# A two-block transformer kernel with the input loaded first, the memory products inside the first mixer, and loads, weight parts and scaling moved at the seams

## The chip, the cores and the metric

The kernel runs on one core of a Trainium2 chip. The time is device microseconds (us) of one execution of the whole program; less is better. TensorE is called PE here, VectorE DVE, ScalarE ACT and SyncE SP. The clock of PE has two levels, 1.2 and 2.4 GHz; a granted clock of 1.00 in a profile row is the upper one.

## The reference

All arithmetic is float32, on 256 rows of 1024 columns. `first_block` has two layers: a differential attention mixer with a dense feed-forward, and a gated recurrent mixer (HGRN2) with an eight-expert feed-forward, then a norm. Two layers of a second block follow (attention over compressed, selected and sliding keys with a gated MLP, a feed-forward with a convolution, a gated embedding). What the change touches:

```
def rms_norm(x, g):
    y = x * rsqrt(mean(x * x, -1) + EPS) * g

def memory_attention(q_mem, mem, mem_norm_g, w_mem_kv):
    kv = rms_norm(mem, mem_norm_g) @ w_mem_kv          # 1024 -> 512: keys and values of 4 heads
    ...

# mixers 1 and 2 both read the same mem, each with its own gain and weights
x = x + diff_attention_mixer(rms_norm(x, a_norm_mix), mem, ...)   # q, k, v, q_mem = h @ w_in
x = x + dense_swiglu(rms_norm(x, dense_norm), ...)
x = x + hgrn2_mixer(rms_norm(x, b_norm_mix), mem, ...)
x = x + moe_swiglu(rms_norm(x, moe_norm), ...)
return rms_norm(x, final_norm)                          # input of the second block
```

The differential mixer subtracts two softmax maps, p0 - lambda p1, where lambda comes from four small vectors; the recurrent mixer has a bound made from logits.

## The kernel before

The program is written out engine by engine, without a scheduler: each engine executes its instructions in the order in which the code issues them, and semaphores tie them together. The residual `X` lies as 2 x 128 rows. A stage is a norm, a set of projections, the stage's own work, and an addition to `X`.

Weights come in 1 MB pieces, in the order of one plan, on SP's queue into a ring of four slots (`weight_ring`). ACT casts a piece to its high part (L121), DVE subtracts to make the low part (L131); three slots hold such parts. PE then multiplies in split form: high by high, high by low, low by high (L147 to L149), three matmuls for each 128x128 tile on 256 columns, 48 products for a piece. `W.scalar_high(c)` and `W.vector_low(c)` issue every cast or low up to piece c that is not issued yet, at the place in ACT's or DVE's order where they are called.

A norm is `norm_columns`: ACT squares and sums half of `X` (L411), DVE the other half (L429), DVE makes the mean (L364), ACT the root (L413), DVE the inverse (L366) and two diagonals (L435); PE multiplies 16 blocks of `X`, for two halves, with the diagonals, which scales and turns them (32 products, L403); ACT makes the high part with the gain (L420), DVE the low (L441). With `full`, DVE also writes the plain product (L445). With `busy`, PE runs products with no use (`keep_busy`, L378) while it waits.

At the start `constants_and_memory` loads mem and four constants, computes lambda and the bound, normalises mem, loads x and twelve tables, and projects mem with four split pieces. Then `differential_mixer` normalises x and projects it with ten pieces; three come first, the others one per step of a loop over attention maps: PE's scores(s) (L679), DVE's row maxima (L860), ACT's exponentials (L803), DVE's combination (L877), PE's turning of p(s) (L690). `HALVES` says which piece PE takes in which step, `AHEAD` which cast and low.

In the second block a layer begins with five loads issued by ACT (`second_layer`, L1989), its feed-forward with two (L2638, L2639). Behind the experts is a branch on the number of rows that an expert received, then `final_norm`: two squares on ACT (L355), root (L358), a scaled copy of each half (L360, L371), and the gain (L1953).

## Time and profile before

| | |
|---|---|
| median of 3 runs | 2525.55 us (2524.81 to 2530.07) |
| profiled execution, its own time | 2524.55 us |
| its span | 2523.2 us |
| PE busy | 2323.9 us, 92% |
| DVE busy | 1793.2 us, 71% |
| ACT busy | 1340.4 us, 53% |
| granted clock of PE over the run | 0.959 |

Start times are us from the span's start. The span begins with loading; the first mixer lasts to about 212, the dense feed-forward to 413, the recurrent mixer to 575, the experts to 1615, then two layers of the second block with their seams at about 1829, 2033, 2072, 2277 and 2486. A busy share of 92% is an average: around each norm PE is idle for some microseconds or runs filler, and these places have to be read by themselves.

### The profile page before, as it was taken

The page shows a single profiled execution, that of the slowest core. Times are in us where ns is not written, and L with a number is a line of the kernel's source. Part 1 is how long each engine was busy: PE and PEld are TensorE (multiplying, and loading weights), DVE is VectorE, ACT ScalarE, POOL GpSimd, SP SyncE. Part 2 cuts the span into 40 slices and gives each one's busy share as a digit, 9 for nine tenths or more (in the row PEclk, how much of TensorE's full clock was granted, in tenths as well). Part 3 has the DMA queues.
Part 4 walks back from the last instruction along what each step waited for, and adds up shares of the span by engine and source line. Part 5 has one row for each costly group of instructions (what it writes and reads, how often), then busy time and mean ns, then how long its engine had stood idle before and what let it go on. Part 6 is the DMA issues. An engine that isn't in the chain of part 4 may idle for free. (4 is left out here: it accounts for less than half of the span.)

```text
span 2523.2 us, 33202 instructions
## 1 busy us (share of the span) xinstructions
PE 2323.9 (92%) x13465; PEld 2030.8 (80%) x13466; DVE 1793.2 (71%) x2224; ACT 1340.4 (53%) x1454; POOL 0.2 (0%) x5
## 2 busy tenths in 40 slices
PE   2888999987999999999999999898799989879998
PEld 2877999976888888888888888687689978768997
DVE  3455556765898989898989898535488863538885
ACT  3453334544777777777777777435343343533333
POOL 0000000000000000000000000000000000000000
PEclk9899999998999999999999999898799998979999
DMA  5233554323998989898989899433045541404542
GB/s 188 105 113 114 187 184 151 133 84 123 346 377 335 369 343 369 341 368 343 369 343 368 344 360 374 168 117 134 34 163 188 196 166 68 150 34 149 198 172 79
DMA packets 78817, 551.80 MB, mean 219 GB/s; under 512 B 9835, under 2 KB 10633, under 8 KB 12485
## 3 DMA queue, kind: packets, MB, share of 16 engines
q1 hardware_dynamic: 74160, 540.05, 56.9%
q10 hardware_dynamic: 4500, 9.58, 1.1%
q8 instruction: 109, 1.79, 0.3%
q14 instruction: 48, 0.39, 0.0%
HBM read 548.54 MB, written 1.05 MB: 218 GB/s over the span
## 5 line engine op out<-in xcount | busy, mean ns | idle before, releaser
L131 DVE TENSOR_TENSOR weights_low<-weight_ring,weights_high 128x2048 fp32r<-128x2048 f32 x504 | 1152.1, 2291 | 289.9 <-ACT weights_high L121 277.1
L121 ACT CAST weights_high<-weight_ring 128x2048 fp32r<-128x2048 f32 x504 | 960.2, 1908 | 124.0 <-PE banks L149 112.1
L147 PE MATMUL banks<-weights_high,hidden_columns_high 128*128 128x512 f32 (+1 forms) x1592 | 582.9, 366 | 21.6 <-DVE weights_low L131 6.7
L149 PE MATMUL banks<-weights_high,hidden_columns_low 128*128 128x512 f32 (+1 forms) x1592 | 568.1, 357 | 0.0
L148 PE MATMUL banks<-weights_low,hidden_columns_high 128*128 128x512 f32 (+1 forms) x1592 | 567.9, 357 | 0.0
L147 PE MATMUL banks<-hidden_columns_high,weights_high 128*128 128x256 f32 x1312 | 379.7, 289 | 33.4 <-DVE hidden_columns_low L618 20.2
L148 PE MATMUL banks<-hidden_columns_low,weights_high 128*128 128x256 f32 x1312 | 378.2, 288 | 0.0
L149 PE MATMUL banks<-hidden_columns_high,weights_low 128*128 128x256 f32 x1312 | 377.9, 288 | 0.0
L147 PEld LDWEIGHTS banks<-weights_high,hidden_columns_high 128*128 128x128 f32 x1592 | 311.0, 195 | 62.8 <-issue 15.8
L149 PEld LDWEIGHTS banks<-weights_high,hidden_columns_low 128*128 128x128 f32 x1592 | 310.2, 195 | 40.2
L148 PEld LDWEIGHTS banks<-weights_low,hidden_columns_high 128*128 128x128 f32 x1592 | 311.3, 196 | 35.5
L147 PE MATMUL banks<-weights_high,gated_columns_high 128*128 128x512 f32 x736 | 289.5, 393 | 5.1 <-DVE gated_columns_low L1739 3.6
L147 PEld LDWEIGHTS banks<-hidden_columns_high,weights_high 128*128 128x128 f32 x1312 | 258.7, 197 | 37.0 <-DVE hidden_columns_low L618 20.8
L148 PE MATMUL banks<-weights_low,gated_columns_high 128*128 128x512 f32 x736 | 288.4, 392 | 0.0
L149 PE MATMUL banks<-weights_high,gated_columns_low 128*128 128x512 f32 x736 | 288.4, 392 | 0.0
L148 PEld LDWEIGHTS banks<-hidden_columns_low,weights_high 128*128 128x128 f32 x1312 | 258.7, 197 | 1.1
L149 PEld LDWEIGHTS banks<-hidden_columns_high,weights_low 128*128 128x128 f32 x1312 | 258.6, 197 | 0.0
L147 PEld LDWEIGHTS banks<-weights_high,gated_columns_high 128*128 128x128 f32 x736 | 139.2, 189 | 36.1 <-issue 5.9
L149 PEld LDWEIGHTS banks<-weights_high,gated_columns_low 128*128 128x128 f32 x736 | 139.0, 189 | 29.4
L148 PEld LDWEIGHTS banks<-weights_low,gated_columns_high 128*128 128x128 f32 x736 | 139.1, 189 | 27.3
L1029 ACT ACTIVATE silu_columns<-arena 128x256 f32<-128x256 f32 x44 | 18.4, 418 | 213.6 <-DVE arena L1045 213.6
L1735 ACT CAST gated_columns_high<-banks 128x256 fp32r<-128x256 f32 x112 | 41.7, 372 | 141.2 <-PE banks L1685 140.8
(376 smaller groups left out, 1900.2 us busy)
## 6 DMA issues: line engine op xcount, KB each, us to landing
weight_ring<-in_moe_ff SPq DMA_DIRECT2D x336, 1024.0 KB, 5.1
weight_ring<-in_conv_ff SPq DMA_DIRECT2D x66, 1024.0 KB, 4.8
weight_ring<-in_dense_ff SPq DMA_DIRECT2D x33, 1024.0 KB, 4.9
weight_ring<-in_w_in SPq DMA_DIRECT2D x18, 1024.0 KB, 4.8
weight_ring<-in_b_w_in SPq DMA_DIRECT2D x13, 1024.0 KB, 4.8
weight_ring<-in_a_w_in SPq DMA_DIRECT2D x10, 1024.0 KB, 4.8
weight_ring<-in_cmp_w SPq DMA_DIRECT2D x8, 1024.0 KB, 4.8
weight_ring<-in_w_o SPq DMA_DIRECT2D x8, 1024.0 KB, 6.2
```

The lines of the kernel that those rows point to most:

```text
L121: act.copy(self.high[:, s % PARTS, :], self.raw[:, c % RAWS, :]).then_inc(self.high_made.sem, self.high_made.one())
L131: vec.tensor_tensor(self.low[:, s % PARTS, :], self.raw[:, c % RAWS, :], f32(self.high[:, s % PARTS, :]), ALU.subtract).then_inc(self.low_ ...
L147: pe.matmul(to, lh, rh, start=first, stop=False)
L148: pe.matmul(to, lh, rl, start=False, stop=False)
L149: return pe.matmul(to, ll, rh, start=False, stop=last)
L1029: act.activation(SG[:, j % 2, :], gate, ACT.Silu).then_inc(silued.sem, silued.one())
L1735: act.copy(AH[:, n % 4, :], bank(6 + n % 2)[:, 0:S]).then_inc(gate_high.sem, gate_high.one())
```

## The change

The start only issues loads: x, ident, gains and mem on ACT's queue; weight pieces, small parameters and tables on SP's. The norm of x is the first work. Mem's norm lies behind it, mem is turned with two diagonals like x, and its four pieces are multiplied as plain float32 by PE between the first pieces of the mixer (`memory_turn_tensor`, `memory_piece_tensor`), so they need no cast and no low. Lambda and bound come behind scores(0). Each piece in the loop stands one step earlier.

At the seams, `issue` puts loads behind the root on ACT; the parts of the next stage's first pieces are asked for at the end of the stage before; `tail` lets ACT's squares start ahead of the last additions; the fillers of the second block's norm are 24 rather than 70 and stand before both layers; `final_norm` has one combined operation per half; two idle square roots are put behind the experts and behind layer 0's last projections.

```
-    mem_kv = W.plan([dr[w][c] for w in ("a_w_mem_kv", "b_w_mem_kv") for c in range(2)])
-    a_in = W.plan([dr["a_w_in"][c] for c in (0, 3, 6, 9, 1, 4, 7, 2, 5, 8)])
+    for plan, name, c in ((a_in, "a_w_in", 0), (a_in, "a_w_in", 3), (mem_kv, "a_w_mem_kv", 0), (a_in, "a_w_in", 6),
+                          (mem_kv, "a_w_mem_kv", 1), (a_in, "a_w_in", 9), (mem_kv, "b_w_mem_kv", 0), (mem_kv, "b_w_mem_kv", 1),
...
+        plan.append(W.plan([dr[name][c]], split=plan is a_in))
...
@@ norm_columns @@
         def scalar():
-            earlier(act, x_done, x_in, turned, rows_v, step, W.used, evac_v, blocks, gate_low, finish_v)
-            act.activation(XN[:, 0, :], X[:, 0, :], ACT.Square, ...)
+            if x_done.base:
+                act.wait_ge(x_done.sem, x_done.base - tail)
+            act.activation(scratch[:, 0, :], X[:, 0, :], ACT.Square, ...)
             act.wait_ge(averaged.sem, averaged.at(1))
             act.activation(ssq, ssq, ACT.Sqrt).then_inc(rooted.sem, rooted.one())
-            earlier(act, *loaded)
+            earlier(act, x_done, *loaded)
+            if issue is not None:
+                issue()
...
         def vector():
...
+            if early:
+                W.vector_low(first)
...
-    def constants_and_memory():
+    def constants_in():
+        act.dma_start(X[:], dr["x"]).then_inc(x_in.sem, x_in.one())
+        for dst, name in ((IDENT, "ident"), (GAINS, "gains")):
+            act.dma_start(dst[:], dr[name]).then_inc(const_in.sem, const_in.one())
+        act.dma_start(XN[:], dr["mem"]).then_inc(mem_in.sem, mem_in.one())
+        W.sync_loads(RAWS - 1)
+        for dst, name in ((SMALL, "small"), (LBL, "b_lb_logits")):
+            sp.dma_start(dst[:], dr[name]).then_inc(small_in.sem, small_in.one())
...
+            sp.dma_start(dst, dr[name]).then_inc(tables_in.sem, tables_in.one())
+        vec.wait_ge(const_in.sem, 32)
...
@@ differential_mixer @@
+        def memory_turn_tensor(m):
+            for t in range(TT):
+                pe.wait_ge(memory_rows.sem, memory_rows.at(t + 1 - TT))
+            if m:
+                pe.wait_ge(memory_kept.sem, memory_kept.at(2))
...
+                        last = pe.matmul(bank(i)[:, ...], XN[:, t, c * P:(c + 1) * P], DIAGM[:, t, :], start=True, stop=True)
+        def memory_piece_tensor(j):
+            pe.wait_ge(*W.arrived(c))
+            pe.wait_ge(memory_gained.sem, memory_gained.at(4 * (j // 2) + 4))
+            for s in range(2):
+                for i in range(KT):
+                    ops = (HT[:, i, cut], w[:, i, :]) if j % 2 else (w[:, i, cut], HT[:, i, :])
+                    last = pe.matmul(bank(j)[:, s * 256:(s + 1) * 256], *ops, start=i == 0, stop=i == KT - 1)
...
-            for n in range(3):
-                piece_tensor(n, 0, 1)
+            piece_tensor(0, 0, 1)
+            memory_turn_tensor(0)
+            piece_tensor(1, 0, 1)
+            memory_piece_tensor(0)
+            piece_tensor(2, 0, 1)
+            memory_piece_tensor(1)
+            memory_turn_tensor(1)
+            piece_tensor(3, 0, 1)
+            memory_piece_tensor(2)
+            memory_piece_tensor(3)
...
-        HALVES = {0: (3, 0, 1), 1: (4, 0, 1), ... 6: (9, 0), 7: (9, 1)}
+        HALVES = {0: (4, 0, 1), 1: (5, 0, 1), ... 5: (9, 0), 6: (9, 1)}
...
@@ end of the first mixer (ACT, DVE) @@
+            W.scalar_high(dense_w + 1)
+            W.vector_low(dense_w + 1)
...
@@ end of the recurrent mixer (ACT, DVE) @@
-            W.scalar_high(b_out + 3)
+            W.scalar_high(moe_w + 1)
-            W.vector_low(b_out + 3)
+            W.vector_low(moe_w + 1)
...
@@ end of a second layer's mix (ACT, DVE) @@
+            W.scalar_high(conv_w[layer] + 1)
-            W.vector_low(out_w[layer] + 3)
+            W.vector_low(conv_w[layer] + 1)
...
@@ experts, ACT, behind the last sum @@
+            act.activation(idle, idle, ACT.Sqrt).then_inc(step_a.sem, step_a.one())
...
@@ final_norm @@
-            scale_scalar(X, XN, ssq)
+            act.activation(XN[:, 0, :], X[:, 0, :], ACT.Square, ...)
+            act.activation(ssq, ssq, ACT.Sqrt).then_inc(rooted.sem, rooted.one())
+            W.scalar_high(in_w[0])
...
+                vec.scalar_tensor_tensor(X[:, t, :], X[:, t, :], ssq[:, t:t + 1], FING[:, :], ALU.mult, ALU.mult).then_inc(
...
@@ second_layer @@
-        norm_columns(g_pre, first, (columns_in,), full=True, busy=None if layer else (4, 70, AH))
+        if layer:
+            pe.wait_ge(evac.sem, evac.n - 3)
+        norm_columns(g_pre, first, (columns_in,), full=True, busy=(4, 24, AH), issue=load_layer, tail=0 if layer else 1,
+                     early=layer == 0)
...
-            earlier(pe, hid_low, hid_high, gained, columns_in)
+            earlier(pe, hid_low, hid_high, columns_in)
```

Three places show how instructions move. The first is DVE in the first mixer, from the first mixer's first weight lows to the combination of map 0; `weights_low` is L131's product, the ISA rows are the row maxima, four such pairs for map 0. Before:

```order
L131 TENSOR_TENSOR weights_low<-weight_ring,weights_high 128x2048 x3
L860 ISA arena,statistics<-banks,layer_columns 128x128
L860 ISA statistics 128x1
...
L131 TENSOR_TENSOR weights_low<-weight_ring,weights_high 128x2048
L873 RECIPROCAL statistics<-statistics 128x4
L874 SCALAR_TENSOR_TENSOR statistics<-statistics,less_lambda 128x2
L877 SCALAR_TENSOR_TENSOR arena<-arena,statistics 128x128
```

And the same place after the change:

```order
L131 TENSOR_TENSOR weights_low<-weight_ring,weights_high 128x2048 x3
L890 ISA arena,statistics<-banks,layer_columns 128x128
L890 ISA statistics 128x1
...
L872 RECIPROCAL one_less_bound<-bound 128x6
L873 TENSOR_TENSOR one_less_bound<-one_less_bound,bound 128x6
...
L877 TENSOR_TENSOR less_lambda<-lambda_exponentials 128x1
L878 TENSOR_SCALAR less_lambda<-less_lambda 128x1
L880 CAST level_masks<-arena 128x1024
L131 TENSOR_TENSOR weights_low<-weight_ring,weights_high 128x2048
L903 RECIPROCAL statistics<-statistics 128x4
```

The bound, lambda and the level masks now stand between the maxima of map 0 and its combination, and the three lows ahead of the maxima are those of pieces 3 to 5 rather than 2 to 4 of the mixer.

The second place is DVE at the end of the first mixer, from the last low of the mixed columns to the dense feed-forward's first products. Before:

```order
L916 SCALAR_TENSOR_TENSOR hidden_columns_low<-banks,gain_a,hidden_columns_high 128x256 x4
L953 TENSOR_TENSOR residual<-residual,banks 128x512 x4
L429 ISA normalised_rows,statistics<-residual 128x1024
...
L441 SCALAR_TENSOR_TENSOR hidden_columns_low<-banks,gains,hidden_columns_high 128x256 x8
L131 TENSOR_TENSOR weights_low<-weight_ring,weights_high 128x2048 x3
```

After:

```order
L946 SCALAR_TENSOR_TENSOR hidden_columns_low<-banks,gain_a,hidden_columns_high 128x256 x4
L131 TENSOR_TENSOR weights_low<-weight_ring,weights_high 128x2048 x2
L986 TENSOR_TENSOR residual<-residual,banks 128x512 x4
L433 ISA normalised_rows,statistics<-residual 128x1024
...
L447 SCALAR_TENSOR_TENSOR hidden_columns_low<-banks,gains,hidden_columns_high 128x256 x8
L131 TENSOR_TENSOR weights_low<-weight_ring,weights_high 128x2048
```

Two of the lows have moved from behind the norm to ahead of the four additions to the residual.

The third place is ACT from the branch behind the experts to the first cast of the second block; `in_cmp_b` to `in_post_mix_g` are the layer's five loads. Before:

```order
L1936 UNCONDITIONAL_BRANCH
L355 ACTIVATE normalised_rows,statistics<-residual 128x1024 x2
L358 ACT_TABLE_LOAD
L358 ACTIVATE statistics<-statistics 128x2
L360 ACTIVATE normalised_rows<-residual,statistics 128x1024
L1989 DMA compressed_bias<-in_cmp_b 15x128
...
L1989 DMA row_gain<-in_post_mix_g 128x1024
L411 ACTIVATE normalised_rows,statistics<-residual 128x1024
L413 ACTIVATE statistics<-statistics 128x2
L420 ACTIVATE hidden_columns_high<-banks,layer_columns 128x256 x8
L121 CAST weights_high<-weight_ring 128x2048 x3
```

After:

```order
L1974 UNCONDITIONAL_BRANCH
L1984 ACT_TABLE_LOAD
L1984 ACTIVATE normalised_rows,statistics<-residual 128x1024
L1986 ACT_TABLE_LOAD
L1986 ACTIVATE statistics<-statistics 128x2
L121 CAST weights_high<-weight_ring 128x2048
L413 ACTIVATE normalised_rows,statistics<-residual 128x1024
L415 ACTIVATE statistics<-statistics 128x2
L2031 DMA compressed_bias<-in_cmp_b 15x128
...
L2031 DMA row_gain<-in_post_mix_g 128x1024
L424 ACTIVATE hidden_columns_high<-banks,layer_columns 128x256 x8
L121 CAST weights_high<-weight_ring 128x2048 x2
```

One square and the scaled copy are gone, a cast and the five loads have other places, and there are two table loads behind the branch where there was one.

## Rows read from the trace of the kernel before

**Rows 1.** Waits of PE: waiter, releaser, us in total, times, longest.
```profile
PE banks L147 <- DVE weights_low L131: 18.0, 6, 5.1
PE banks L403 <- DVE gated_columns L435: 15.6, 4, 8.6
PE banks L1526 <- DVE arena L1558: 9.2, 1, 9.2
```

**Rows 2.** Windows over first pieces: PE, PEld, DVE, ACT, POOL busy, clock, DMA share, GB/s.
```profile
88.86:96.40 7.54, 7.54 (x50) 7.54 (x51) 2.29 (x1) 0.80 (x2) 0.00 (x0) 0.77 0.39 140
224.50:232.80 8.30, 8.29 (x50) 8.30 (x51) 4.26 (x2) 2.43 (x3) 0.00 (x0) 0.69 0.83 293
423.34:429.33 5.99, 5.99 (x51) 5.99 (x51) 3.48 (x2) 2.04 (x3) 0.00 (x0) 1.00 0.20 51
1643.29:1650.60 7.31, 7.31 (x50) 7.31 (x51) 4.26 (x2) 0.01 (x1) 0.00 (x0) 0.80 0.86 334
1841.61:1850.25 8.64, 8.64 (x50) 8.64 (x51) 4.26 (x2) 2.41 (x2) 0.00 (x0) 0.66 0.89 321
```

**Rows 3.** Time line of the first mixer, DVE and PE: start, us, instruction, idle before.
```profile
79.00 1.23 DVE L429 CUSTOM_DVE_ANT_0 normalised_rows<-residual 128x1024 f32<-128x1024 f32 x1 [1.30 <-ACT memory_keys_values_b L579]
...
81.54 5.44 PE L403 MATMUL banks<-gated_columns,residual 128*128 128x128 f32 x32 [3.44 <-DVE gated_columns L435]
...
107.79 0.93 PE L679 MATMUL banks<-arena 64*128 64x128 f32 x8
...
116.97 0.55 PE L690 MATMUL banks<-identity,arena 128*128 128x128 f32 x3 [1.44 <-DVE arena L877]
...
125.04 0.55 PE L690 MATMUL banks<-identity,arena 128*128 128x128 f32 x3 [0.71 <-DVE arena L877]
```

**Rows 4.** DMA issues of the first 30 us: KB each, us from issue to landing.
```profile
gains<-in_gains ACTq DMA_DIRECT2D x1, 28.0 KB, 12.2
```

**Rows 5.** Time line of the second block's norms, ACT and PE.
```profile
1830.14 1.06 ACT L411 ACTIVATE normalised_rows<-residual 128x1024 f32<-128x1024 f32 x1 [3.97 <-DVE statistics L429]
...
1832.66 3.81 PE L403 MATMUL banks<-gated_columns,residual 128*128 128x128 f32 x32 [1.78 <-DVE gated_columns L435]
...
2078.74 5.87 PE L403 MATMUL banks<-gated_columns,residual 128*128 128x128 f32 x32 [8.65 <-DVE gated_columns L435]
...
2089.15 0.36 PE L147 MATMUL banks<-weights_high,hidden_columns_high 128*128 128x256 f32 x1 [4.54 <-DVE hidden_columns L445]
```

**Rows 6.** Time line of the seam to the dense feed-forward, DVE and ACT.
```profile
212.21 0.69 DVE L953 TENSOR_TENSOR residual<-residual,banks 128x512 f32<-128x512 f32 x1 [0.67 <-PE banks L149]
...
220.14 5.50 ACT L121 CAST weights_high<-weight_ring 128x2048 fp32r<-128x2048 f32 x3
```

**Rows 7.** Time line of the seam to the experts, PE and DVE.
```profile
584.35 3.63 PE L1521 MATMUL banks<-router,hidden_columns 128*128 128x8 f32 x32
...
587.22 4.49 DVE L131 TENSOR_TENSOR weights_low<-weight_ring,weights_high 128x2048 fp32r<-128x2048 f32 x2 [8.81 <-ACT weights_high L121]
```

**Rows 8.** Time line of PE, plain float32 products of the second block.
```profile
1692.83 3.66 PE L2138 MATMUL banks<-weight_ring,arena 128*30 128x256 f32 x16
...
2032.75 7.13 PE L2655 MATMUL banks<-weight_ring,arena 128*128 128x512 f32 x16 [1.50 <-DVE arena L2618]
```

**Rows 9.** Window of L2207's instructions alone: PE, PEld busy, clock, DMA share, GB/s.
```profile
1762.00:1766.00 4.00, 3.67 (x8) 2.42 (x8) 0.57 0.00 0
```

**Rows 10.** Time line from the branch to the second block, PE, ACT and DVE.
```profile
1615.51 17.69 PE L378 MATMUL banks<-gated_columns_high 128*128 128x512 f32 x70 [5.75 <-PEq L1936]
...
1617.69 1.28 ACT L358 ACT_TABLE_LOAD   x1
...
1620.61 2.36 DVE L1953 TENSOR_TENSOR residual<-normalised_rows,row_gain 128x1024 f32<-128x1024 f32 x2 [0.43 <-ACT normalised_rows L360]
...
1625.72 1.06 ACT L411 ACTIVATE normalised_rows<-residual 128x1024 f32<-128x1024 f32 x1 [5.14 <-issue]
...
1638.47 2.47 DVE L445 TENSOR_TENSOR hidden_columns<-banks,layer_columns 128x512 f32<-128x512 f32 x4
```

More of the change, by code:

```diff
@@ L349, in program @@
         ple_w[layer] = W.plan([of_layer("w_ple_gate", layer, c, 4) for c in range(4)])
-    def scale_scalar(src, dst, ssq):
-        for t in range(TT):
-            act.activation(dst[:, t, :], src[:, t, :], ACT.Square, accum_out=ssq[:, t:t + 1]).then_inc(
-                squared.sem, squared.one())
-        act.wait_ge(averaged.sem, averaged.at(1))
-        act.activation(ssq, ssq, ACT.Sqrt).then_inc(rooted.sem, rooted.one())
-        act.wait_ge(inverted.sem, inverted.at(1))
-        act.activation(dst[:, 0, :], src[:, 0, :], ACT.Copy, scale=ssq[:, 0:1]).then_inc(rows_a.sem, rows_a.one())
     def root_vector(ssq, width, count):
@@ L378, in keep_busy, with norm_columns @@
             pe.matmul(bank(n), ops[:, 0, 0:P], ops[:, 0:2, :], start=True, stop=True)
-    def norm_columns(gain, first, loaded=(), parts=True, full=False, rows=False, meanwhile=None, busy=None):
+    def norm_columns(gain, first, loaded=(), parts=True, full=False, rows=False, meanwhile=None, busy=None, scratch=None,
+                     issue=None, tail=0, early=False):
         begin()
         ssq = stat(TT)
+        scratch = XN if scratch is None else scratch
         def turned_bank(i):
@@ L780, in tensor, with memory_gain_scalar, memory_copy_scalar @@
             release_out(3, last)
+        def memory_gain_scalar(m):
+            for i in range(4):
+                act.wait_ge(memory_turned.sem, memory_turned.at(4 * m + i + 1))
+                for k in range(2):
+                    c = 2 * i + k
+                    last = act.activation(HT[:, c, :], bank(i)[:, k * S:(k + 1) * S], ACT.Copy, scale=GAINS[:, 1 + 2 * m, c:c + 1])
+                last.then_inc(memory_gained.sem, memory_gained.one())
+        def memory_copy_scalar(j):
+            act.wait_ge(W.used.sem, W.used_at[mem_kv[j]])
+            kv = (KVA, KVB[:, :, :])[j // 2]
+            act.copy(kv[:, 2 * (j % 2):2 * (j % 2) + 2, :], bank(j).rearrange("p (s n) -> p s n", s=2)).then_inc(
+                memory_kept.sem, memory_kept.one())
         def piece_scalar(n):
             kind, c = PIECES[n]
-            act.wait_ge(W.used.sem, W.used_at[a_in + n])
+            act.wait_ge(W.used.sem, W.used_at[a_in[n]])
             if kind == "q":
@@ L829, in scalar @@
             earlier(act, step, finish_v, p_turned, valued)
-            for n in range(3):
-                W.scalar_high(a_in + n + 2)
-                piece_scalar(n)
+            W.scalar_high(a_in[1])
+            piece_scalar(0)
+            memory_gain_scalar(0)
+            W.scalar_high(a_in[2])
+            piece_scalar(1)
+            memory_copy_scalar(0)
+            W.scalar_high(a_in[3])
+            piece_scalar(2)
+            memory_copy_scalar(1)
+            memory_gain_scalar(1)
+            W.scalar_high(a_in[4])
+            piece_scalar(3)
+            for j in (2, 3):
+                memory_copy_scalar(j)
+            W.scalar_high(a_in[5])
+            act.wait_ge(step.sem, lambda_ready[0])
+            act.activation(LB, LB, ACT.Exp).then_inc(step_a.sem, step_a.one())
+            act.wait_ge(multiplied.sem, multiplied.at(1))
+            act.activation(E2, bank(2)[:, 0:2], ACT.Exp).then_inc(step_a.sem, step_a.one())
             for s in range(N + 1):
@@ L953, in vector @@
                 vec.tensor_tensor(part, part, bank(4 + 2 * t + h), ALU.add).then_inc(x_done.sem, x_done.one())
+        earlier(vec, p_turned, valued, evac, gates_made)
+        for n in (1, 2):
+            W.vector_low(a_in[n])
+        small_vector()
         tensor()
@@ L1507, in experts @@
         g_moe = GAINS[:, 5, :]
-        norm_columns(g_moe, moe_w, parts=False, rows=True, busy=(2, 16, AH))
+        norm_columns(g_moe, moe_w, parts=False, rows=True, busy=(2, 16, AH), tail=2)
         begin()
@@ L2014, in in_tensor @@
             pe.wait_ge(evac.sem, evac.at(4))
+            earlier(pe, gained)
             for t in range(TT):
@@ L2674, in second_layer @@
         projections(ple_w[layer], ["rows"] * 4, [copy_rows(MX, c, func=ACT.Sigmoid) for c in range(4)], gate_embedding)
+        if layer + 1 < NL:
+            act.activation(idle, idle, ACT.Sqrt).then_inc(step_a.sem, step_a.one())
     def store():
```

272 lines of the change are left out of this document (120 added, 152 removed).

## The prediction

> **What bounds the kernel now.** I began with the busy shares of the page: TensorE (PE) works 92% of the span, so only time in which PE stands still, or runs at the lower of its two clock levels, can be won. The second view is PE's waits by releaser [rows 1]; three groups sit where the diff edits: L147 waits 18.0 us for `weights_low` (first weight parts behind a norm), L403 15.6 us for the diagonal of L435 (the root of a norm), and L1526 once 9.2 us (routing). Third come the windows over the first weight piece behind a seam [rows 2], where the reader sees the second price of a wait: a piece is 48 products and takes 5.99 us at granted clock 1.00 where PE ran through (423.34), but 7.31 to 8.64 us at a mean clock of 0.66 to 0.80 behind a wait. So a wait that vanishes is worth its length and up to 2.6 us more. Last, the time line of each seam.
>
> **The start and the first mixer.** Before, the memory is normalised and projected first: the first mixer's norm starts at 79.00, its first product at 88.86, scores(0) at 107.79, the turning of p(0) at 116.97 and of p(1) at 125.04 [rows 2, 3]. After, x stands first on ACT's queue with ident and gains behind it, and DVE's squares wait for gains: 12.2 us from issue to landing [rows 4], issued some 1.7 us in as before, so about 13.9. From DVE's squares to L403 is 2.54 us (79.00 to 81.54) [rows 3], so 16.5. PE has done nothing by then; its 32 turning products take 5.4 to 5.9 us behind a long wait and 3.8 otherwise [rows 3, 5], and 7.2 until the last high part stands, so 23.7. The cast of piece 0 (1.9, from 5.50 for three [rows 6]) and its low (2.25, from 4.49 for two [rows 7]) give the first product at 27.9.
>
> From there I add up PE's own work: piece 0 at 8.2 (a slow first piece of rows 2), three pieces at 6.0, two turnings of memory at 3.75, 0.65 for a copy that the second turning waits for, and four plain float32 memory pieces of 16 products. The trace has no such product (128x128 weights on 256 columns) at full clock. From one side: 512 columns took 7.13 us for 16, hence 0.223 for 256, and 256 columns with only 30 weight columns 3.66 for 16, 0.229 [rows 8]. From the other: the eight of L2207 took 3.67 us, 0.459 each, but at a granted clock of 0.57 [rows 9]. I take 0.225, for PE is warm by then: 3.6 us a piece; 7.3 is kept for the range. Together 27.9 + 8.2 + 3 x 6.0 + 2 x 3.75 + 0.65 + 4 x 3.6 = 76.65 for scores(0), 31.1 earlier than before.
>
> Not all of it stays. In DVE's new order three lows stand ahead of the maxima of map 0, and the third needs a cast that ACT issues behind the copy of the last memory piece: I take 0.6 + 1.9 + 2.3 = 4.8 us behind scores(0), where before the maxima began about 0.95 behind it. So the turning of p(0), 9.18 behind scores(0) before [rows 3], comes 13.05 behind it, at 89.7. The bound and lambda work and the level cast (some 2 us of DVE) lie beside ACT's exponentials and cast: nothing, or up to 2 if these are shorter. PE meanwhile has piece 4 and scores(1), to about 84.7, and stands 5 us; that step, 8.07 before, becomes 9.7, as its piece runs 2.3 slow and the chain of cast and low starts late. Turn of p(1) at 99.4 rather than 125.04: **25.6** gained, which I carry unchanged to the mixer's end, since each later step goes round maxima, exponentials, cast, low and combination as before. Bounds: 14.8 less with memory pieces of 7.3, 31 with no stall at map 0.
>
> SP's queue has the small parameters and twelve tables behind its first four weight pieces now, and the fifth piece behind them. The tables are needed at about 84 and the fifth piece at 55; I cost this at nothing, and it would cost only what a load lands later than these.
>
> **Seam to the dense feed-forward.** Before, casts follow the highs (220.14) [rows 6], and the product waits until 224.50 for the low [rows 1, 2]. After, two lows stand ahead of the adds on DVE and hold the last of these back, by half a low as I estimate, 1.15 (it ran at 212.21 [rows 6]); but the product then needs only the hidden columns' lows, 1.0 behind the highs: 222.3, so 2.2. With a wait below 2 us left, its first piece goes like that at 88.86, 7.54 rather than 8.30 [rows 2]: **3.0** in all, between 0 (lows that delay the adds by as much) and 5. The seam to the recurrent mixer has its parts early already: 0.
>
> **Seam to the experts.** Two casts and the two lows from 587.22, 4.49 us, hold DVE until 591.71, while the first half of the router's 32 products, from 584.35, was through at about 586.2 [rows 7]. Moved ahead of the adds the lows set routing free 5.5 earlier, for 0.15 of delay: **5.3** of L1526's 9.2, the rest being routing itself.
>
> **Experts to second block.** An idle square root now stands behind the experts, as if to load the root's table early. ACT's order says otherwise: a branch lies between, and behind it one table load stands ahead of Square and another ahead of the root. Each is 1.28 [rows 10]. From the branch at 1615.5: load 1.3, Square 1.15, load 1.3, root and inverse 0.45, and two combined scalings at 1.3 (L1953 took 1.18 a row) [rows 10] end at 1622.2, where L1953 ended at 1622.97: 0.8. What follows brings more. The five loads stood before Square at 1625.72 (5.14 idle, "issue") [rows 10]; now DVE's squares start at 1622.2 and L403 could at 1624.8. In fact the filler set L403: 70 matmuls, 17.69 us, to 1633.2 [rows 10]. Twenty-four end at about 1623, a gap of 1.7; behind one of 1.78, L403 ran in 3.81 [rows 5]. From L403 to the end of the lows were 5.5 us (1633.0 to L445 at 1638.47 [rows 10]); the loads, now between root and highs, add some 0.75: 1631.1. The weights' low is made by then, and L445 (2.47) no longer stands ahead of the product: 12.2 earlier than 1643.29, and 1.1 of clock, as no wait is left (7.31 to 6.2 [rows 2]): **13.3**. Bounds: 10, with PE at the lower level there, and 16, if the table loads lie in the branch's shadow.
>
> **Mix to convolution feed-forward, twice.** ACT's Square at 1830.14 stood behind two load issues and ended last [rows 5]; behind the adds alone it would end with DVE's squares, 1.15 earlier. The product came 8.95 behind L403 (1832.66 to 1841.61 [rows 2, 5]) and needs only 5.65 now, the lows' 5.5 and a hand-over: 3.3. Then 8.64 becomes 6.0 [rows 2]: 2.6. So 7.05, twice: **14.1**, not under 9 (without the clock). Feed-forward to embedding: PE's 7.13 of L2655 [rows 8] hides it all: 0.
>
> **Layer 0 to layer 1.** The five issues (3.0) and one table load leave the chain; no branch lies here. Twenty-four fillers end at 2075.5, so L403 starts 3.2 earlier than 2078.74 and warm, 3.75 rather than 5.87 [rows 5]: 2.1. The product at 2089.15 waited for L445 [rows 5], 2.4 with its hand-over, which falls away; and 1.3 of clock as in the seam before. **9.0**, or 6 if the loads, now behind the root, hold the highs.
>
> **Sum**: 25.6 + 3.0 + 5.3 + 13.3 + 14.1 + 9.0 = 70.3. From the profiled execution's 2524.55 that is 2454.3; the median of the runs shown lies 1.0 above that execution, well inside 0.2% (5 us, about what a measurement of this kernel can tell from no change). I say 2454.
>
> **Rivals.** *The price of float32.* If the memory products cost 0.459 [rows 9], 4 x 3.7 = 14.8 us come back: 2469. Against it: the low clock of that row, and rows 8. Chance 0.1. The Trainium skill, page "FP8 and Floating Point Precision", section "TensorE Precision Notes", speaks for it: true FP32 goes through the array in four passes. Against a split product's pace of 0.12 that would be 0.48, dearer than the three products which it replaces, and 4 x 4.1 = 16.4 us back, 2470; the 0.223 of rows 8 disagrees.
>
> *The start gives back more.* Half of the 25.6 is lost, as PE waits at every step for DVE's low and combination: 2467. For it: PE waited 1.44 and 0.71 at the first two turnings already [rows 3]. Against: no step has more casts than before. Chance 0.15.
>
> *Table loads in the shadow of the branch, and PE warm throughout*: 3 to 8 better, 2448. Chance 0.1.
>
> *Slower.* The filler falls from 70 to 24. Should PE stay at 1.2 GHz behind it through the input projections and on, each piece costs 6 us more; 12 pieces use up the 70, and 14 make it 2538. Against: behind waits of 3 to 5 us the first piece alone paid, 2.6 at most [rows 2]. Chance 0.03.
>
> *The early parts do nothing*, for they only delay the adds by as much: start, fillers and loads remain, about 2475. Chance 0.04.
>
> My sum keeps 0.58, with 2446 to 2463 as its own range; leaving out no more than 2 in 10, I take 2442 to 2472. Faster by over 0.2%: 0.96; within it 0.01; slower 0.03.
>
> **What would show it.** First product near 28, scores(0) near 77, a PE wait of some 5 us at the first turning of p; 16 memory products in 3.6; L1526's wait near 4; two table loads at the final norm; first pieces behind the seams near 6 to 6.5 us. It is wrong if a memory product takes over 0.3, if L403 behind the shorter fillers runs at the lower level, or if waits come back at the mixer's later turnings.

## The result, and the profile after

The changed kernel takes 2483.25 us (median of 4 runs, 2481.7 to 2485.77) against 2526.51 for the kernel before: a ratio of 0.9829, interval 0.9808 to 0.985, so 43 us faster. Timed once more with the experiments it was 0.9831 (0.981 to 0.9851). The forecast was 2454, with 2442 to 2472: the sign was right, the size was not. The profiled execution took 2484.02 us (span 2482.7), 40.5 less than the one of before; the stages below compare these two.

| mark on PE | before | after | gained so far | forecast so far |
|---|---|---|---|---|
| scores(0) | 107.79 | 92.47 | 15.3 | 31.1 |
| turn of p(0) | 116.97 | 105.10 | 11.9 | 27.3 |
| turn of p(1) | 125.04 | 114.92 | 10.1 | 25.6 |
| end of the first mixer (filler) | 212.01 | 205.88 | 6.1 | 25.6 |
| end of the dense feed-forward (filler) | 413.59 | 404.02 | 9.6 | 28.6 |
| first product behind routing | 597.23 | 582.72 | 14.5 | 33.9 |
| branch behind the experts | 1615.51 | 1606.04 | 9.5 | 33.9 |
| layer 0, end of mix (filler) | 1823.92 | 1804.19 | 19.7 | 47.2 |
| layer 0, embedding's products | 2032.75 | 2005.92 | 26.8 | 54.25 |
| layer 1, end of mix (filler) | 2271.07 | 2237.58 | 33.5 | 63.25 |
| layer 1, embedding's products | 2479.89 | 2439.33 | 40.6 | 70.3 |

Read by differences: from the first mixer's end on, the seams gave 34.4 of the 44.7 forecast; the first mixer gave 6.1 of 25.6. So the larger part of the miss is in the first 206 us.

The waits of PE that answer to [rows 1] (waiter, releaser, us in total, times, longest):

```profile
PE banks L403 <- DVE gated_columns L439: 20.4, 6, 16.8
PE banks L657 <- DVE arena L907: 12.2, 4, 4.3
PE banks L147 <- DVE statistics L564: 8.6, 1, 8.6
PE banks L686 <- DVE arena L940: 6.3, 1, 6.3
...
PE banks L147 <- DVE hidden_columns L452: 4.3, 2, 2.2
...
PE banks L1563 <- DVE arena L1595: 3.5, 1, 3.5
...
PE banks L147 <- DVE weights_low L131: 1.6, 1, 1.6
```

What [rows 1] showed has gone as forecast: `weights_low` 18.0 to 1.6, routing 9.2 to 3.5, and L403's 15.6 to 3.6, for 16.8 of its 20.4 is the program's first wait, when PE has nothing yet to do. In their place stand four rows: a wait of the first product for a statistic of mem (L564), the turnings L657 and L686 in the mixer's loop, and a wait for L452, the plain columns with their gain. The prediction has only a part of them, the 4.29 of L657 at p(0), for which it said some 5.

The time line of PE in the first mixer and at the dense seam, which answers to [rows 3] (start, us, instruction, idle before and what ended it):

```profile
31.73 0.55 PE L147 MATMUL banks<-hidden_columns_high,weights_high 128*128 128x256 f32 x1 [8.59 <-DVE statistics L564]
...
85.47 7.07 PE L627 MATMUL banks<-weight_ring,hidden_columns 128*128 128x256 f32 x32
92.47 0.93 PE L646 MATMUL banks<-arena 64*128 64x128 f32 x8
...
105.10 0.90 PE L657 MATMUL banks<-identity,arena 128*128 128x128 f32 x3 [4.29 <-DVE arena L907]
...
148.48 0.90 PE L657 MATMUL banks<-identity,arena 128*128 128x128 f32 x3 [3.99 <-DVE arena L907]
...
164.50 0.55 PE L657 MATMUL banks<-identity,arena 128*128 128x128 f32 x3 [3.60 <-DVE arena L907]
...
178.70 1.12 PE L686 MATMUL banks<-identity,arena 128*128 128x128 f32 x4 [6.27 <-DVE arena L940]
...
215.71 0.35 PE L147 MATMUL banks<-hidden_columns_high,weights_high 128*128 128x256 f32 x1 [1.89 <-DVE hidden_columns_low L447]
```

The row at 85.47 is one memory piece: 7.07 us, not 3.6. The code issues 2 x 8 = 16 matmuls for a piece, and the row counts 32. The same instructions grouped by shape, from 31 to 96 us (count | busy us, mean ns | idle before):

```profile
L627 PE MATMUL banks<-hidden_columns,weight_ring 128*128 128x256 f32 x64 | 14.1, 379 | 0.0
L627 PE MATMUL banks<-weight_ring,hidden_columns 128*128 128x256 f32 x64 | 14.1, 379 | 0.0
```

There are 128 records for 4 x 16 = 64 matmuls: the trace has two records for each of these plain float32 matmuls, and four pieces take 28.2 us, 0.44 for one matmul.

What DVE does ahead of the first product:

```profile
25.83 4.49 DVE L131 TENSOR_TENSOR weights_low<-weight_ring,weights_high 128x2048 fp32r<-128x2048 f32 x2 [0.91 <-ACT weights_high L121]
30.24 1.22 DVE L564 CUSTOM_DVE_ANT_0 hidden_columns<-normalised_rows 128x1024 f32<-128x1024 f32 x1
```

The low of piece 0 stands at 28.1, when the product could start; but the square of mem counts on the same semaphore (`step`) on which the product waits, and stands behind the low of the next piece. The product starts at 31.73.

PE at the later seams, answering to [rows 5, 7, 10]:

```profile
595.13 0.50 PE L147 MATMUL banks<-weights_high,hidden_columns_high 128*128 128x512 f32 x1 [1.94 <-DVE hidden_columns_low L1655]
...
607.06 0.50 PE L147 MATMUL banks<-weights_high,hidden_columns_high 128*128 128x512 f32 x1 [1.65 <-DVE weights_low L131]
...
1606.04 7.27 PE L375 MATMUL banks<-gated_columns_high 128*128 128x512 f32 x24 [5.70 <-PEq L1974]
1615.25 5.43 PE L403 MATMUL banks<-gated_columns,residual 128*128 128x128 f32 x32 [1.95 <-DVE gated_columns L439]
...
1624.92 0.39 PE L147 MATMUL banks<-weights_high,hidden_columns_high 128*128 128x256 f32 x1 [2.14 <-DVE hidden_columns L452]
...
2048.58 3.73 PE L403 MATMUL banks<-gated_columns,residual 128*128 128x128 f32 x32
...
2056.54 0.58 PE L147 MATMUL banks<-weights_high,hidden_columns_high 128*128 128x256 f32 x1 [2.18 <-DVE hidden_columns L452]
```

Both layers of the second block begin with a wait for L452, 2.14 and 2.18 us, though the wait for `gained` was taken from the code. The windows over the first pieces, answering to [rows 2] (PE, PEld, DVE, ACT, POOL busy, clock, DMA share, GB/s), show the clock behind such a wait:

```profile
215.71:222.50 6.79, 6.79 (x44) 6.79 (x45) 2.29 (x1) 2.06 (x2) 0.00 (x0) 0.75 0.39 128
1624.92:1632.20 7.28, 7.28 (x48) 7.28 (x49) 4.34 (x2) 0.23 (x1) 0.00 (x0) 0.77 0.56 200
1632.20:1638.20 6.00, 6.00 (x52) 6.00 (x52) 2.29 (x1) 2.38 (x2) 0.00 (x0) 1.00 0.30 113
1817.60:1824.00 6.40, 6.40 (x56) 6.40 (x55) 2.84 (x2) 1.89 (x2) 0.00 (x0) 1.00 0.38 122
2056.54:2064.00 7.46, 7.46 (x50) 7.46 (x51) 2.14 (x1) 0.00 (x0) 0.00 (x0) 0.78 0.35 141
```

Behind the mix (1817.60) the clock is 1.00, as forecast; in the other three first pieces it is 0.75 to 0.78, and 48 products take about 7.3 us, where the prediction took 6.2 at layer 0 and credited 1.3 of clock at layer 1. The piece behind layer 0's first (1632.20) is at 1.00 again. ACT in the mixer's loop and behind the branch:

```profile
173.32 1.92 ACT L121 CAST weights_high<-weight_ring 128x2048 fp32r<-128x2048 f32 x1
175.25 1.28 ACT L807 ACT_TABLE_LOAD   x1
...
1606.00 1.28 ACT L1984 ACT_TABLE_LOAD   x1 [10.34 <-PEq L1974]
...
1608.46 1.28 ACT L1986 ACT_TABLE_LOAD   x1
```

The two table loads behind the branch are there as the order of ACT said. Above them, a cast stands ahead of the table load of a head's norm in the loop (step 9); the third experiment is about that.

### The profile page after: what moved, and what is told of

It is laid out like the page before. It is cut to its first block and busy times, and to the rows that moved or that the text cites. A ratio compares the mean times of both kernels' runs of the same rounds, so it can differ in the third digit from the quotient of the medians.

```text
span 2482.7 us, 33149 instructions
## 1 busy us (share of the span) xinstructions
PE 2326.2 (94%) x13436; PEld 2028.7 (82%) x13437; DVE 1776.1 (72%) x2221; ACT 1333.1 (54%) x1457; POOL 0.2 (0%) x5
## 5 line engine op out<-in xcount | busy, mean ns | idle before, releaser
L131 DVE TENSOR_TENSOR weights_low<-weight_ring,weights_high 128x2048 fp32r<-128x2048 f32 x500 | 1143.2, 2290 | 312.1 <-ACT weights_high L121 301.3
L147 PE MATMUL banks<-weights_high,hidden_columns_high 128*128 128x512 f32 (+1 forms) x1560 | 574.8, 368 | 16.4 <-DVE hidden_columns L452 4.3
L149 PE MATMUL banks<-weights_high,hidden_columns_low 128*128 128x512 f32 (+1 forms) x1560 | 560.1, 359 | 0.0
L148 PE MATMUL banks<-weights_low,hidden_columns_high 128*128 128x512 f32 (+1 forms) x1560 | 559.4, 359 | 0.0
L147 PE MATMUL banks<-hidden_columns_high,weights_high 128*128 128x256 f32 x1280 | 365.8, 286 | 10.5 <-DVE statistics L564 8.6
L148 PE MATMUL banks<-hidden_columns_low,weights_high 128*128 128x256 f32 x1280 | 364.7, 285 | 0.0
L149 PE MATMUL banks<-hidden_columns_high,weights_low 128*128 128x256 f32 x1280 | 364.7, 285 | 0.0
L147 PEld LDWEIGHTS banks<-hidden_columns_high,weights_high 128*128 128x128 f32 x1280 | 248.4, 194 | 12.8 <-DVE statistics L564 8.8
L148 PEld LDWEIGHTS banks<-hidden_columns_low,weights_high 128*128 128x128 f32 x1280 | 248.2, 194 | 1.0
L149 PEld LDWEIGHTS banks<-hidden_columns_high,weights_low 128*128 128x128 f32 x1280 | 248.2, 194 | 0.0
```

Source lines behind the costliest of these rows:

```text
L131: vec.tensor_tensor(self.low[:, s % PARTS, :], self.raw[:, c % RAWS, :], f32(self.high[:, s % PARTS, :]), ALU.subtract).then_inc(self.low_ ...
L147: pe.matmul(to, lh, rh, start=first, stop=False)
L148: pe.matmul(to, lh, rl, start=False, stop=False)
L149: return pe.matmul(to, ll, rh, start=False, stop=last)
```

## The experiments

Lines are cited as in the kernel after.

**Half of the memory products.** The theory: a plain float32 matmul costs 0.44, so the memory term was mis-sized by half, and the first mixer is late for that. The rival: the start is lost in waits at every step of the loop. This kernel leaves out half of the terms of the memory's projections.

```
-                for i in range(KT):
+                for i in range(KT // 2):
...
-                    last = pe.matmul(..., start=i == 0, stop=i == KT - 1)
+                    last = pe.matmul(..., start=i == 0, stop=i == KT // 2 - 1)
```

> The changed kernel with half of the memory products left out (four of the eight column tiles of each of the four memory pieces). Theory (a plain float32 product on 256 columns costs 0.45, because the trace shows it as two records of 0.223, so that I counted half of them): a piece falls from 7.2 to 3.6 us, scores(0) comes 14 us earlier, near 78, and most of it reaches the end of the mixer: some 10 to 14 us less in all. Rival (PE is not what is late in the first mixer; the chain of ACT and DVE is): scores(0) earlier, but the mixer ends less than 4 us earlier than its 206.

```profile
L627 PE MATMUL banks<-hidden_columns,weight_ring 128*128 128x256 f32 x32 | 7.2, 379 | 0.0
L627 PE MATMUL banks<-weight_ring,hidden_columns 128*128 128x256 f32 x32 | 7.2, 379 | 0.0
```

```profile
200.47 0.36 PE L147 MATMUL banks<-hidden_columns_high,weights_high 128*128 128x256 f32 x1 [1.89 <-DVE hidden_columns_low L447]
```

64 records remain of 32 matmuls and 14.4 us of the 28.2, 13.8 less. The dense feed-forward's first product came at 200.47 rather than 215.71, 15.2 earlier: all of the 13.8 passed through to the mixer's end. Of the 1.4 beyond it, 0.9 was there from the start, for the first product came at 30.81 rather than 31.73 in this execution. The kernel took 2472.59, ratio 0.977 (0.9753 to 0.9788). The theory holds; the loop does not take the gain back.

**Both squares of mem on ACT.** The theory: the first product waits for `step`, counted by L564, and not for its own data. The rival: its low is late anyway.

```
-        act.activation(..., XN[:, 0, :], ACT.Square, accum_out=ssq[:, 0:1]).then_inc(squared.sem, squared.one())
-        vec.wait_ge(mem_in.sem, 16)
-        chained(vec.tensor_tensor_reduce(..., XN[:, 1, :], XN[:, 1, :], 1.0, 0.0, ALU.mult, ALU.add, ssq[:, 1:2]))
+        for t in range(TT):
+            act.activation(..., XN[:, t, :], ACT.Square, accum_out=ssq[:, t:t + 1]).then_inc(squared.sem, squared.one())
...
-        root_vector(ssq, D, 1)
+        root_vector(ssq, D, TT)
```

> The changed kernel, but both squares of mem on ACT, none on DVE. Theory (PE's first product waits on DVE's step counter, in which the square of mem counts, and this stands behind the low of piece 1): the first product moves from 31.7 to about 28.2, 3.6 earlier, and the end of the mixer by as much, 3 to 4 us in all. Rival (the product waits for something else that is as late, the low of piece 0 or ACT's high part): first product after 30.5, under 1 us in all.

PE's first product:

```profile
28.33 0.55 PE L147 MATMUL banks<-hidden_columns_high,weights_high 128*128 128x256 f32 x1 [5.13 <-DVE weights_low L131]
```

It waits for its low now, and comes 3.4 earlier, at 28.33, where the prediction had 27.9. At the end of the dense feed-forward 3.0 of that was left (401.03 against 404.02). The total, 2483.35, ratio 0.9812 (0.9798 to 0.9827), cannot be told from the changed kernel's. The wait is settled by the trace alone.

**Casts on even steps.** The theory: at the odd steps a cast of 1.9 us lies in the chain that PE waits for. At steps 5 and 9 ACT has the root of a head's norm behind it, with a table load (at step 5 a second one ahead of the exponentials that follow); at step 7 there is no root, but DVE's low, made from this cast, stands ahead of the combination.

```
-        AHEAD = {0: 6, 1: 7, 2: 8, 3: 9, 4: 10, 5: 11, 7: 12, 9: 13}
+        AHEAD = {0: 6, 1: 7, 2: 8, 3: 9, 4: 10, 6: 11, 8: 12, 10: 13}
```

> The changed kernel with the last three casts and lows of the first mixer at steps 6, 8 and 10 as before the change, in place of 5, 7 and 9. Theory (at odd steps they stand in the chain that leads to the next combination and root; at 6 and 10 they do not): PE's waits of 3.99, 3.60 and 6.27 fall by 4 us in sum and the mixer ends near 202 rather than 206. Rival (PE waits because it has less to do in these steps; the chain is as long as before): under 1 us, the waits only move.

PE's time line:

```profile
144.12 0.55 PE L657 MATMUL banks<-identity,arena 128*128 128x128 f32 x3
...
153.35 0.47 PE L147 MATMUL banks<-weights_high,gated_columns_high 128*128 128x512 f32 x1 [3.26 <-DVE gated_columns_low L946]
...
166.12 0.90 PE L657 MATMUL banks<-identity,arena 128*128 128x128 f32 x3 [3.12 <-DVE arena L907]
...
171.97 1.12 PE L686 MATMUL banks<-identity,arena 128*128 128x128 f32 x4 [2.90 <-DVE arena L940]
...
187.50 0.47 PE L147 MATMUL banks<-weights_high,hidden_columns_high 128*128 128x512 f32 x1 [1.93 <-DVE hidden_columns_low L946]
```

The waits of 3.99 at p(5) and of 3.60 at p(7) are gone, and that of 6.27 is 2.90; new ones stand at 153.35 (3.26) and, where a cast is now, at p(8) (3.12 at 166.12). In the changed kernel the product of the last row came at 194.40: here it is 6.9 earlier, 0.3 of it from an earlier start. That is more than the 4.0 that the loop lost to the kernel before, because the kernel before had a cast at step 5 as well: there p(4) to p(5) took 9.33, in the changed kernel 9.31, here 5.25. So 4.1 of the gain is new, and only 2.5 is won back from the loss: from p(5) to the product of the last row the kernel before took 41.9, the changed kernel 45.9, this one 43.4. In the total: 2478.69, ratio 0.9801 (0.9781 to 0.9821), 0.003 (7 us) less than the changed kernel's, as the trace has it, but with intervals that still overlap.

**A wait for each bank of the gained columns.** The theory: `banks_free()`, which every stage calls first, still waits for all four multiplications of L452 by the gain, for they read the banks; waiting for them bank by bank frees the first product.

```
+            gained.known = gained.base
             for n in range(5):
...
+                if n < 4:
+                    pe.wait_ge(gained.sem, gained.base - 3 + n)
```

> The changed kernel, but in the second block's first projection each product waits only for the plain product that reads its own bank, not for all four. Theory (the wait for the plain products of DVE was not removed by the change, since the function that frees the banks still waits for all of them): the two waits of 2.1 us ahead of the first product of both layers fall to about 0.3, 3 to 4 us in all. Rival (the product waits for the weights or for ACT, and these end at the same time): under 1 us.

```profile
1623.72 0.36 PE L147 MATMUL banks<-weights_high,hidden_columns_high 128*128 128x256 f32 x1 [0.73 <-DVE hidden_columns L452]
```

The waits for L452 fell from 4.3 to 1.3 in sum. From the first product of layer 0's gated embedding (2018.52) to the end of layer 1's mix the changed kernel takes 219.06, this one 215.72: 3.3 less, the wait and the clock behind it, for layer 1's first piece now ran at a granted clock of 1.00 rather than 0.78. Layer 0's did too, 1.00 rather than 0.77, but there the filler had also run otherwise (8.62 us, as in the last section). The total, 2480.12, ratio 0.9802 (0.9787 to 0.9816), lies 0.003 under the changed kernel's ratio, with intervals that overlap.

**The changed kernel again**, as the partner of the three below.

> The changed kernel once more, as a yardstick for the variants on the same chip and for how much a stage varies from one profile to the next. Theory (the experts took 993.4 us in its first profile and 990.7 before the change, and the 2.7 is variation of this stage, not a loss by the change): the stage from first to last group of products differs by some us from 993.4, and the ratio to the kernel before is again 0.981 to 0.985. Rival (the change costs the experts something fixed): 993 to 994 again.

It took 2487.76 against 2529.69. Its traced execution has 1005.78 us from the experts' first product to their last sum, where the first profile has 1000.32.

**Filler at two seams.** The theory: the clock costs 1.6 at the experts' first group and 1.6 at layer 0's L403, and filler ahead of them (15 products behind the router's, 32 rather than 24 at layer 0) gives it back.

```
+            keep_busy(4, 15, AH)
...
-        norm_columns(..., busy=(4, 24, AH), ...)
+        norm_columns(..., busy=(4, 24 if layer else 32, AH), ...)
```

> The changed kernel with 15 filler matmuls behind the router's products and 32 rather than 24 ahead of the second block's first norm. Theory (after these waits PE runs at the lower clock level, and that eats part of the gain): from L1563 to the first cast behind the first expert's group 17.7 us as before the change, not 20.1; L403 of the second block's first norm 3.8, not 5.4; 3 to 4 us in all. Rival (the clock there is chance or the following work hides it): under 1 us.

```profile
593.14 0.50 PE L147 MATMUL banks<-weights_high,hidden_columns_high 128*128 128x512 f32 x1 [2.13 <-DVE hidden_columns_low L1656]
...
603.48 0.50 PE L147 MATMUL banks<-weights_high,hidden_columns_high 128*128 128x512 f32 x1 [1.66 <-DVE weights_low L131]
```

The first group takes 10.34 rather than 11.9 (595.13 to 607.06), and begins 2.0 earlier: 3.6 at this point. The earlier start comes again with the same filler in the run with all mends below; the group's 1.6 does not, and is not shown to be the filler's work. At layer 0 the longer filler set L403 itself (9.76 behind the branch at 1608.11), and the first product came 18.3 behind the branch: against 18.9 in the first profile, but 17.4 in the trace of the changed kernel beside it, so no gain and rather a loss. The total, 2485.91, ratio 0.9823 (0.9807 to 0.984), cannot be told from the changed kernel's 2487.76.

**No idle root behind the experts.** The theory: it does not load the root's table early for what follows, and its only effect is one table load more behind the branch, ahead of Square.

```
-            act.activation(idle, idle, ACT.Sqrt).then_inc(step_a.sem, step_a.one())
```

> The changed kernel without the idle square root behind the experts. Theory (that operation does not load the root's table early; it leads to one load more behind the branch): one table load between branch and root instead of two, the scaled rows 1.28 us earlier, and L403 of the second block 1.0 to 1.3 earlier (its filler allows 1.95); 1 us in all. Rival (the idle root helps, or a load there is hidden): the rows come no earlier, or later.

```profile
1607.35 1.06 ACT L1983 ACTIVATE normalised_rows<-residual 128x1024 f32<-128x1024 f32 x1 [11.90 <-PEq L1973]
...
1608.52 1.28 ACT L1985 ACT_TABLE_LOAD   x1
```

Square starts with the branch, and one load of the two is left. L403 came 7.93 behind the branch rather than 9.2, which is the one load's 1.28. That the idle root causes the load is shown; why Square gets one there stays open, for elsewhere it needs none behind a root (in the kernel before, L411 behind L358). The other idle root, behind layer 0's last projections, was not tested. The total, 2487.01, ratio 0.9832 (0.9815 to 0.985), does not show it.

**All of these together** (the filler of layer 0 left at 24).

> All mends together: both squares of mem on ACT, casts at steps 6, 8 and 10, the wait for the plain products by bank, 15 fillers behind the router, no idle root behind the experts. By the single runs' traces: 3.4 at the start, 6.6 in the mixer, 1.5 to 2 at each of two layers, some 2.4 at the experts, 1.2 at the final norm: 15 to 17 us less than the changed kernel, near 0.977 of the kernel before. If these gains hide one another: under 8 us, 0.980 or more.

```profile
583.39 0.80 PE L147 MATMUL banks<-weights_high,hidden_columns_high 128*128 128x512 f32 x1 [2.13 <-DVE hidden_columns_low L1654]
...
595.27 0.50 PE L147 MATMUL banks<-weights_high,hidden_columns_high 128*128 128x512 f32 x1 [1.65 <-DVE weights_low L131]
```

2467.02, ratio 0.9751 (0.9736 to 0.9766): 20.7 less than the changed kernel measured beside it, and faster than both kernels. Single mends of 1.3 to 7 us, most of them invisible one by one, add up to something that the measurement can tell. It is more than the 15 to 17 expected. By the traces of the two, 9.7 us are won at the mixer's end, 2.4 more at the experts' first product, 4.5 at layer 0 from the branch to the end of its mix, and 3.4 at layer 1: the two layers gave more than was expected of them. The experts' first group took 11.88 here, with the 15 filler products ahead of it.

**How steady the experts' stage is.** The stage table gives back 5.0 us there, and no line of that stage was changed beyond its seam. Either the change makes it slower, or it varies. Two more executions of each kernel:

> The kernel before once more, for its experts' stage. Theory (this stage varies by some us from one execution to the next, whatever the kernel): from the first group's first product to the first product of the last sum not 996.0 us as in its first trace but 1000 to 1009, as in the nine traces of the changed kernel and its variants. Rival (the change costs this stage 4 to 10 us, by the clock or by where the weights arrive): 995 to 998 again.

> The changed kernel on the same chip, for the same stage. Theory: within 3 us of what the kernel before takes here. Rival: 4 to 10 us above it.

> The kernel before a second time on this chip, to see how far two executions of one kernel lie apart in the experts' stage. Theory: by 1 to 6 us. Rival: by less than 1 us, so that the difference to the changed kernel is its own.

> The changed kernel a second time on this chip, for the same spread. Theory: apart from its first by 1 to 6 us, and around the kernel before. Rival: less than 1 us from its first and 4 to 10 us above the kernel before.

One window each from the experts' first product to their last sum: the kernel before, twice

```profile
610.38:1613.61 1003.23, 991.92 (x4551) 813.20 (x4551) 883.36 (x636) 720.05 (x588) 0.00 (x0) 1.00 0.92 350
```

```profile
608.60:1608.27 999.67, 990.78 (x4550) 813.42 (x4550) 883.33 (x636) 719.70 (x588) 0.00 (x0) 1.00 0.92 351
```

and the changed one

```profile
595.47:1596.33 1000.86, 991.21 (x4550) 813.58 (x4551) 883.66 (x636) 719.75 (x589) 0.00 (x0) 1.00 0.92 351
```

```profile
595.45:1599.50 1004.05, 992.04 (x4550) 813.27 (x4550) 883.05 (x636) 720.18 (x589) 0.00 (x0) 1.00 0.92 350
```

The first profiles had 996.03 and 1000.32. So the kernel before took 996.0, 999.7 and 1003.2, the changed one 1000.3, 1000.9, 1004.05 and 1005.8: means 3.1 apart, with 5.5 to 7 us between executions of one kernel. The four taken side by side for this question have means 1.0 apart. Most of the 5.0 can be chance. What of it is the change stays open; a candidate of 1.6 is the first group, 11.9 us in these four executions of the changed kernel, but in the kernel before 10.33 twice and 11.9 once.

## Why the prediction was wrong in size

The forecast gain was 70.3 and the profiled pair shows 40.5, so 29.8 are missing: 15.5 up to p(1), 4.0 in the rest of the loop, 5.0 in the experts, 3.0 and 2.3 at the seams to the second block's two layers. The largest of them, the memory pieces, would have given 2468 alone, inside the range; the others carried the time beyond it. All three signs of being wrong that the prediction names came: a memory product over 0.3, L403 at the lower level behind the shorter filler (granted clock 0.67 at layer 0), and waits at the mixer's later turnings.

**The memory pieces: the failed step.** "I take 0.225 ... 3.6 us a piece". They take 28.2 us in all rather than 14.4: 13.8, the largest error. The mistake was in reading [rows 8]: the "x16" of L2655 are records, and its loops issue 8 matmuls, so 7.13 us are 0.89 for one at 512 columns and 0.45 at 256. The 0.229 of L2138 has the same fault: its loop issues 8, so 3.66 us are 0.46 for one. So has the 0.459 of [rows 9]: L2207's loops issue 2 x 2 = 4 matmuls, 0.92 each, at a granted clock of 0.57. That 0.459 comes near the true price is luck: halving the price by the count and a clock near half offset each other, and the rival "the price of float32", which took its price there and got 0.1, was right by that luck. The first experiment shows 0.45 per matmul, and that what is saved here arrives at the mixer's end. The 32 products of L403 and of the router, as the text ahead of the prediction counts them, are records too, of 16 matmuls; there only the whole row's time was used, and nothing hangs on it. The rule of the Trainium skill cited there (page "FP8 and Floating Point Precision", section "TensorE Precision Notes": true FP32 goes through the array in four passes) agrees with the trace after all: 0.44 measured, where the estimate from that rule was 0.48. The prediction held a miscounted row against it.

**The first product, 27.9.** It came at 31.73. The chain up to the low was right (28.1, and 28.33 in the second experiment); the step missing is a wait on a shared counter. Together with the memory this makes scores(0) 17.6 late; 1.8 of that was won back on the way, as piece 0 took 7.6 for 8.2 and the split pieces, turnings and memory pieces came a little under their prices. SP's queue, costed at nothing, cost nothing: in the first 110 us DVE waited for gains (13.2) and ACT for x (4.6), and no other wait for a load stands in the trace's list.

**Scores(0) to p(0).** Forecast 13.05 with a PE wait of 5; measured 12.6 and 4.3. Right.

**"Which I carry unchanged to the mixer's end."** Wrong by 4.0. "No step has more casts than before", said against the rival that the start gives back more, is false: the last casts stand at steps 5, 6, 8 and 10 in the kernel before and at 5, 7 and 9 in the changed one, so steps 7 and 9 have one that they did not have. At step 7, p(6) to p(7) with the step ahead of it, 3.6 were lost (p(5) to p(7) took 12.42 before and 16.02 after). In the kernel before:

```profile
158.61 0.55 PE L690 MATMUL banks<-identity,arena 128*128 128x128 f32 x3 [1.12 <-DVE arena L877]
...
171.03 0.55 PE L690 MATMUL banks<-identity,arena 128*128 128x128 f32 x3 [0.22 <-DVE arena L877]
```

The third experiment shows the casts of odd steps in the chain: with the casts back at 6, 8 and 10, 2.5 of the 4.0 return behind p(5). The other 1.5 stays lost; the halves of piece 9 had moved a step earlier too, and whether that is its cause is not shown. That rival had about the size of the loss (12.8 of the 25.6), but not the cause: by the waits at the steps, which it names, only these 4.0 went.

**The seam to the dense feed-forward**, 3.0: measured 3.4. **Routing**, 5.3: measured 4.9, with L1563's wait at 3.5 for "near 4". Both right.

**The experts**, at nothing: 5.0 given back, mostly within what the stage varies.

**The final norm and layer 0**, 13.3: measured 10.3. The two table loads and the scaled rows came as worked out (rows done 6.7 behind the branch, L403 at 9.2 for 9.3). "L445 (2.47) no longer stands ahead of the product" failed (L452 in the kernel after): `banks_free()` waits for L452 in any case, since those multiplications read the banks that the products overwrite. That cost 2.1 and the clock behind it. L403 itself ran 5.43 rather than 3.8 in this execution, behind a wait of 1.95 where [rows 5] have 3.81 behind 1.78. This part varies: in the changed kernel's four traces the first product came 18.9, 17.4, 17.4 and 18.9 behind the branch, for a forecast of 15.6. **Layer 0 to layer 1**, 9.0: measured 6.7, with the same 2.2; here the clock of L403 was right (3.73). The fourth experiment took the wait away and got 3.3 back.

**Mix to feed-forward**, 7.05 twice: measured 7.1 and 7.1. The product comes as soon as its lows stand, and at clock 1.00. Right.

The filler was no danger: behind 24 products the clock was back at 1.00 with layer 0's second piece, and the rival "slower" does not appear.

## What to carry to other kernels

Before a duration is divided by a count, count the instructions in the code's loops: a trace may record one matmul twice, and then the price of each is halved by mistake. Before a removed wait is credited, look for the same semaphore elsewhere: in a helper that waits for all readers of a buffer, or in a counter which an unrelated instruction raises. When a table of steps is shifted by one, compare old and new step by step: a step may get a cast that it did not have, and what counts is what waits behind it in that step.

## What was not expected of the hardware

A plain float32 matmul of 128x128 weights on 256 columns took 0.44 us at a granted clock of 1.00, where the three products of the split form take 0.37 (a piece of 48 in 5.99): a product in plain float32 saves a cast and a low on other engines and costs PE more, about 7.05 against 6.0 for a piece.

The filler itself does not always run alike, and its slower run was the better one. At layer 0 its 24 products took 7.27 us in the first profile (granted clock 0.77), L403 then waited 1.95 and took 5.43 at 0.67; in another execution of the changed kernel they took 8.63 (0.64), which left a wait of 0.58, and L403 took 3.81 at 1.00:

```profile
1606.88 8.63 PE L375 MATMUL banks<-gated_columns_high 128*128 128x512 f32 x24 [5.50 <-PEq L1974]
1616.09 3.81 PE L403 MATMUL banks<-gated_columns,residual 128*128 128x128 f32 x32 [0.58 <-DVE gated_columns L439]
```

From the branch to the end of L403 that is 14.6 against 13.0 us. The two other traces of the changed kernel fall on either side: 5.44 behind a wait of 2.06, and 3.81 behind 0.94.
